# Projecting tokens 384 to 1023 of a hybrid encoder step beside the expert gathers instead of in the first stage

## The diff under test

The first stage projects tiles 0, 1, 2 and 8 only (512 tokens, in pieces of 384 and 128 columns), and its tensors shrink to these tiles. The spills of that stage go. A new class `Project` projects tokens 384 to 1023 inside `phase_experts`, as 31 beats ahead of chunk 0: 16 blocks of two pieces of 320 tokens (the first eight with the norm of q and k) and 15 rows of tiles. The picks are dealt by the share of chunk 1's cost that is spent.

```diff
+NOW = (0, 1, 2, NT - 1)
+TN = len(NOW) * P
+NOW_COLS = ((0, TC, 0), (TC, TN, SEQ))
...
-                    for k in range(KD):
-                        for c in range(NC):
-                            mm = pe.matmul(ps[:, j, c, 0:TC], w[:, j, k, :], hT[:, k, c * TC:(c + 1) * TC],
+                    for lo, hi, at in NOW_COLS:
+                        for k in range(KD):
+                            mm = pe.matmul(ps[:, j, lo:hi], w[:, j, k, :], hT[:, k, at:at + hi - lo],
                                            start=(k == 0), stop=(k == KD - 1))
...
-                for t in range(NT):
+                for n, t in enumerate(NOW):
...
-            sp.dma_start(qk_b, qk[:, :, TC:SEQ]).then_inc(spilled, 16)
-            sp.dma_start(kb_rows, kb[:, FIRST:NT - 1, :]).then_inc(spilled, 16)
-            sp.dma_start(vb_rows, vb[:, FIRST:NT - 1]).then_inc(spilled, 16)
...
+class Project:
+    W = SEQ - TC
+    HALF = W // 2
+    TILES = W // P
+    QK, BLOCKS, ROWS = 8, 16, 3 * (W // P)
...
+        for n in range(self.BLOCKS):
+            pe.wait_ge(self.w_loaded[n % 3], n // 3 * 16 + 16)
+            if n >= 2:
+                pe.wait_ge(self.evicted, n - 1)
+            for k in range(KD):
+                for c in range(2):
+                    mm = pe.matmul(ps[:, 2 * (n % 2) + c, 0:self.HALF], self.w[n % 3][:, k, :],
+                                   hT[:, k, TC + c * self.HALF:TC + (c + 1) * self.HALF], start=(k == 0), stop=(k == KD - 1))
+            mm.then_inc(self.blk_psum, 1)
+            if 1 <= n <= self.QK:
+                sums(n - 1)
+        for n in range(self.ROWS):
+            r, t = divmod(n, self.TILES)
...
+            for k in range(KD):
+                mm = pe.matmul(ps[:, 6 + n % 2, :], hT[:, k, TC + t * P:TC + (t + 1) * P], self.wr[r % 2][:, k, :],
+                               start=(k == 0), stop=(k == KD - 1))
+            mm.then_inc(self.row_psum, 1)
...
-    beats = []
+    beats = [("block", n, 9.0, 0.5, 1) for n in range(Project.BLOCKS)] + [("row", n, 7.5, 0.6, 1) for n in range(Project.ROWS)]
+    beats.append(("projected", 0, 6, 0, 0))
     for c, tiles in enumerate(CHUNKS):
         NL = len(tiles)
-        picks = [("pick", u, 0, 9.5, 4) for u in range(Dense.PICKS)] if c else []
+        start = len(beats)
         for b in range(8 * NL):
             t = tiles[b % NL]
             beats.append((("attend", c), b, 1.75 * (t + 1) + 0.5, 0.4 + 0.14 * (t + 1), 2))
-            beats += picks[b:b + 1]
...
+        if c:
+            whole, spent, mixed = sum(cost for _, _, cost, _, _ in beats[start:]), 0.0, []
+            for one in beats[start:]:
+                mixed.append(one)
+                spent += one[2]
+                picked = sum(kind == "pick" for kind, *_ in mixed)
+                mixed += [("pick", u, 0, 9.5, 4) for u in range(picked, min(Dense.PICKS, int(spent / whole * (Dense.PICKS + 1))))]
+            beats[start:] = mixed
...
         def _(pe):
+            project.tensor(pe)
             for c in range(2):
                 later[c].tensor(pe)
```

More of the change, by code:

```diff
@@ L392, in _ @@
                     dve.wait_ge(blk_psum[j], i + 2)
[L393 to L396, removed]
+                    dve.tensor_scalar(qk[:, bass.ds(i * 2 + j, 1), :].rearrange("p o t -> p (o t)"), ps[:, j, :],
+                                      bb[:, bass.ds(i * 2 + (first_blk + j), 1)], None, ALU.add).then_inc(blk_taken[j], 1)
             for r, (_, out) in enumerate(value_rows):
-                for t in range(NT):
-                    dve.wait_ge(row_psum, r * NT + t + 1)
-                    a, b = ps_row[:, (r * NT + t) % 2, :], br[:, r, :]
+                for t in range(len(NOW)):
+                    at = r * len(NOW) + t
+                    dve.wait_ge(row_psum, at + 1)
+                    a, b = ps_row[:, at % 2, :], br[:, r, :]
                     if len(out.shape) == 4:
@@ L423, in phase_values_gates_norms @@
         bg = m.sb("b_gates", [GATE_W, 1])
[L424 to L425 removed]
+        sq = m.sb("head_sq", [P, TN])
+        rs = m.sb("head_rs", [P, TN])
         tmp = m.sb("softplus", [GATE_W, T])
@@ L453, in _ @@
             sp.dma_start(io["new_logfT"], lf[0:AH, :]).then_inc(stored, 16)
-            sp.wait_ge(value_taken, NT)
-            sp.dma_start(io["new_v"], va[:, :, :]).then_inc(stored, 16)
+            sp.wait_ge(value_taken, NV)
+            sp.dma_start(io["new_v"][:, 0:FIRST, :], va[:, 0:FIRST, :]).then_inc(stored, 16)
+            sp.dma_start(io["new_v"][:, NT - 1, :], va[:, FIRST, :]).then_inc(stored, 16)
             sp.wait_ge(normed, NQ)
-            sp.dma_start(io["new_kT"], qk[:, 4:8, :]).then_inc(stored, 16)
-            sp.dma_start(q_rows, qk[:, 0:4, TC:SEQ]).then_inc(stored, 16)
-            sp.wait_ge(stored, 64)
+            for lo, hi, at in NOW_COLS:
+                sp.dma_start(io["new_kT"][:, :, at:at + hi - lo], qk[:, 4:8, lo:hi]).then_inc(stored, 16)
+            sp.wait_ge(stored, 80)
         @block.tensor
@@ L469, in _ @@
             pe.wait_ge(value_loaded, 32)
[L470 to L476, removed]
+            for t in range(NQ):
+                if t < NV:
+                    if t >= 2:
+                        pe.wait_ge(value_taken, t - 1)
+                    for k in range(KD):
+                        mm = pe.matmul(ps_v[:, t % 2, :], hT[:, k, NOW[t] * P:(NOW[t] + 1) * P], wr[:, k, :],
+                                       start=(k == 0), stop=(k == KD - 1))
+                    mm.then_inc(value_psum, 1)
                 if t < NQ:
@@ L480, in _ @@
                         pe.wait_ge(mean_ready, t)
-                    for c in range(NC):
-                        mm = pe.matmul(ps_h[:, c, 0:TC], pair_ones, sq[:, c * TC:(c + 1) * TC], start=True, stop=True)
-                    mm.then_inc(summed, 1)
+                    pe.matmul(ps_h[:, :], pair_ones, sq[:, :], start=True, stop=True).then_inc(summed, 1)
         @block.scalar
@@ L759, in scores @@
                 for n in range(NP):
-                    pe.matmul(ps_s[:, j, PAST:W], qbd[:, j, n * P:(n + 1) * P], qk[:, 4 + n, SEQ:T], start=(n == 0), stop=False)
+                    pe.matmul(ps_s[:, j, PAST:W], qbd[:, j, n * P:(n + 1) * P], qk[:, 4 + n, TC:TN], start=(n == 0), stop=False)
                 pe.matmul(ps_s[:, j, PAST:W], stream_rows[0:AH, :], negFn[:, :], start=False, stop=False)
@@ L797, in place_q @@
                     dve.tensor_copy(qbd[rows, j, :].rearrange("p (n c) -> p n c", n=NP)[:, :, hh * LS:(hh + 1) * LS],
-                                    qk[rows, 0:NP, bass.ds(i * (2 * LS) + (j * LS + SEQ), LS)]).then_inc(q_placed[j], 1)
+                                    qk[rows, 0:NP, bass.ds(i * (2 * LS) + (j * LS + TC), LS)]).then_inc(q_placed[j], 1)
             def stream(i, j, more):
@@ L927, in _, with phase_mlstm @@
             dve.wait_ge(done, 1)
-def phase_mlstm(nc, io, qk, kb, vb, rows, cols, states, hbT, ident, causalT, head_rows, qk_b, kb_rows, vb_rows):
-    TILES = (0, 1, 2, NT - 1)
+def phase_mlstm(nc, io, qk, kb, vb, rows, cols, states, hbT, ident, causalT, head_rows):
+    TILES = NOW
     NT_, NPT = len(TILES), FIRST
@@ L1055, in scores @@
                     pe.matmul(ps_a[:, t % 2, P:2 * P], sel[:, :], rows[:, 1, tok], start=True, stop=True)
-                    pe.matmul(ps_a[:, t % 2, 2 * P:3 * P], kT[:, tok], q_of(h, tok), start=True, stop=True).then_inc(a_ready, 1)
+                    pe.matmul(ps_a[:, t % 2, 2 * P:3 * P], kT[:, own_cols(t)], q_of(h, own_cols(t)), start=True, stop=True).then_inc(a_ready, 1)
                 pe.wait_ge(staged, h * 2 + 3)
@@ L1062, in _ @@
                         scores(t + 1)
-                    v = head(vb[:, TILES[t]], h)
+                    v = head(vb[:, t], h)
                     pe.wait_ge(kw_ready, h * NT_ + t + 1)
@@ L1474, with __init__, sync_w, sync_wr @@
 SIDE = 7056
+class Project:
[3 more added lines that the diff above has]
+    QK, BLOCKS, ROWS = 8, 16, 3 * (W // P)
+    def __init__(self, io, m, side, bb, ps, hT, branchT, masks, gqk, spills):
+        self.io, self.bb, self.ps, self.hT, self.gqk = io, bb, ps, hT, gqk
+        self.q_rows, self.qk_b, self.kb_rows, self.vb_rows = spills
+        self.pair_ones = masks[:, 0:P]
+        self.w = [hT[:, :, n * P:(n + 1) * P] for n in range(3)]
+        self.wr = (branchT[:, :, TC:TC + 512], side[:, 0:KD * 512].rearrange("p (k c) -> p k c", k=KD))
+        at = KD * 512
+        self.blk = side[:, at:at + 2 * self.W].rearrange("p (j t) -> p j t", j=2)
+        self.sq = side[:, at + 2 * self.W:at + 4 * self.W].rearrange("p (j t) -> p j t", j=2)
+        self.row = [branchT[:, 4 * j:4 * j + 4, 0:V1] for j in range(2)]
+        self.br = (branchT[:, 0:4, 2 * P:3 * P], branchT[:, 4:8, 2 * P:3 * P], branchT[:, 0:4, SEQ - P:SEQ])
+        self.eps = m.sb("p_eps", [P, 1])
+        one = lambda *names: (m.sem("p_" + n) for n in names)
```

(153 more changed lines are left out.)

60 lines of the change are left out of this document (28 added, 32 removed).

## The program it belongs to

```python
z = h @ w_in + b_in                       # h = rms_norm(x) * g * (1 + scale) + shift, 1024 wide
aq, ak, av, af, bq, bk, bv, bi, bf, bo, ga, gb = split(z)
qa = rms_norm(aq per head of 64) * g_qa;  ka = rms_norm(ak per head of 64) * g_ka
ha = forgetting_attention(qa, ka, av, log_sigmoid(af))      # 8 heads x 64
hb = mlstm(bq, bk, bv, bi, log_sigmoid(bf))                 # 4 heads x 128
hb = rms_norm(hb) * g_hb * sigmoid(bo)
x = x + gt1 * ((sigmoid(ga) * (ha @ w_pa) + sigmoid(gb) * (hb @ w_pb)) @ w_o)
h2 = rms_norm(x) * g_norm2 * (1 + sc2) + sh2
# PEER: 8 heads, each picks 16 of 128*128 experts by two half scores
y = sum over head, k of gate * gelu(expert_u[e] . h2) * expert_v[e]
x = x + gt2 * y
```

## Baseline

| | |
|---|---|
| median of 3 runs | 4836.98 us (4826.63 to 4850.88) |
| profiled execution | 4837.17 us, span 4835.3 us, granted TensorE clock 0.81 |
| busy: PE, DVE, ACT, POOL | 3744.2, 3088.9, 860.8, 1799.2 us |
| first expert gathers | after 1320 us of the span |
| dense experts' matmuls (line 2290), first and last start | 3232.5 and 4733.3 us |
| DMA | 1211.75 MB, mean 251 GB/s |

### Profiler output for the unedited kernel

How to read it: one execution, slowest core, us unless ns; L and a number is a source line. 1 busy time by engine, 2 the same in 40 slices (tenths; PEclk the granted TensorE clock), 3 DMA queues, 4 the chain that set the end, 5 groups by cost and what they waited for, 6 DMA issues and landing times.

```text
span 4835.3 us, 36660 instructions
## 1 busy us (share of the span) xinstructions
PE 3744.2 (77%) x11136; PEld 2123.5 (44%) x11136; DVE 3088.9 (64%) x5993; ACT 860.8 (18%) x1669; POOL 1799.2 (37%) x1567
## 2 busy tenths in 40 slices
PE   7897879967964866877846965569989989998992
PEld 2443555444542443444533534544444444444441
DVE  1122121022117888887986887768988888888887
ACT  1022100011011322112311126741100000000100
POOL 0000000000005566553103663336666666666564
PEclk9996669958985556986658976569999999999996
DMA  6101220012337888996325987679999999999997
GB/s 249 37 29 50 83 92 26 18 71 76 102 141 276 288 299 331 356 336 240 97 63 217 377 326 258 209 253 402 409 407 404 407 403 404 401 408 409 395 396 278
DMA packets 404679, 1211.75 MB, mean 251 GB/s; under 512 B 38924, under 2 KB 133260, under 8 KB 400020
## 3 DMA queue, kind: packets, MB, share of 16 engines
q0 software_dynamic: 221184, 805.40, 43.8%
q10 hardware_dynamic: 107024, 210.04, 11.7%
q1 hardware_dynamic: 76304, 194.34, 11.1%
HBM read 1143.24 MB, written 66.39 MB: 250 GB/s over the span
## 4 chain that ended last, share of the span: by engine, by line
DVE 20%; DMA 15%; PE 15%; issue 9%; POOL 8%; ACT 1%; SPq 0%; ACTq 0%; DVEq 0%; POOLq 0%
DMA expert_rows<-in_expert_u,expert_index 11%; POOL expert_rows L2555 8%; PE ps_all L1978 6%; DVE acc L2764 3%; DVE expert_rows L2748 2%; PE ps_all L2279 2%; DVE keep L2255 1%; PE ps_all L2001 1%; DMA expert_rows<-in_expert_v,expert_index 1%; PE ps_all L1646 1%; DVE half_index L2643 1%; PE ps_all L1616 1%; PE ps_all L1619 1%; DVE half_index L2640 1%; DVE hot L2660 1%
## 5 line engine op out<-in xcount | busy, mean ns | idle before, releaser
L2555 POOL DMA_INDIRECT expert_rows<-in_expert_v,expert_index x768 | 894.7, 1165 | 969.9 <-DVE acc L2764 425.9
L2555 POOL DMA_INDIRECT expert_rows<-in_expert_u,expert_index x768 | 894.2, 1164 | 593.5 <-DVE acc L2764 204.4
L2748 DVE CUSTOM_DVE_ANT_0 expert_rows<-expert_rows,h_rows_sb 128x1024 f32<-128x1024 f32 x768 | 921.9, 1223 | 170.0 <-DMA expert_rows<-in_expert_u,expert_index 161.3
L2764 DVE SCALAR_TENSOR_TENSOR acc<-expert_rows,weights,acc 128x1024 f32<-128x1024 f32 x756 | 935.7, 1290 | 22.9 <-DMA expert_rows<-in_expert_v,expert_index 20.9
L2299 PE MATMUL ps_all<-branchT,side 128*128 128x512 f32 x1536 | 722.0, 622 | 104.1 <-DVE side L2264 97.9
L2290 PE MATMUL ps_all<-hT,branchT 128*128 128x384 f32 x2048 | 696.0, 494 | 48.6 <-ACT side L2238 35.0
L2290 PEld LDWEIGHTS ps_all<-hT,branchT 128*128 128x128 f32 x2048 | 394.1, 193 | 359.3 <-issue 126.9
L2299 PEld LDWEIGHTS ps_all<-branchT,side 128*128 128x128 f32 x1536 | 302.4, 199 | 481.9 <-issue 333.2
L1978 PE MATMUL ps_all<-hT,side 128*128 128x384 f32 x1152 | 400.2, 506 | 69.6 <-ACT hT L2059 20.9
L1978 PEld LDWEIGHTS ps_all<-hT,side 128*128 128x128 f32 x1152 | 226.2, 198 | 232.1 <-ACT hT L2059 21.5
L2279 PE MATMUL ps_all<-keep 128*128 128x128 f32 x768 | 171.5, 410 | 134.1 <-DVE keep L2255 76.3
(11 more groups left out here) (380 smaller groups left out, 4513.1 us busy)
## 6 DMA issues: line engine op xcount, KB each, us to landing
branchT<-in_expert_uT ACTq DMA_DIRECT2D x128, 512.0 KB, 7.4
branchT<-in_expert_vj ACTq DMA_DIRECT2D x128, 512.0 KB, 9.6
w_mod_ring<-in_w_mod SPq DMA_DIRECT2D x12, 2048.0 KB, 10.3
gate_rows<-branchT ACTq DMA_DIRECT2D x12, 2048.0 KB, 11.2
keep<-gate_rows ACTq DMA_DIRECT2D x32, 768.0 KB, 12.3
side<-in_w_blk SPq DMA_DIRECT2D x40, 512.0 KB, 7.0
expert_rows<-in_expert_u,expert_index POOLq DMA_INDIRECT x768, 12.7
expert_rows<-in_expert_v,expert_index POOLq DMA_INDIRECT x768, 11.6
```

The source lines that it names most:

```text
L2555: pool.indirect_dma_start(rows[:, r % ROWS, :], None, io[table], bass.IndirectOffsetOnAxis(ap=eidx[:, q % 3, k:k + 1], axis=0)).then_inc(r ...
L2748: dve.tensor_tensor_reduce(rows[:, r % ROWS, :], rows[:, r % ROWS, :], h2[:, :], 1.0, 0.0, ALU.mult, ALU.add, dot[:, j, k:k + 1]).then_inc ...
L2764: dve.scalar_tensor_tensor(own, rows[:, r % ROWS, :], wgt[:, j, k:k + 1], own, ALU.mult, ALU.add).then_inc(row_used, 1)
```

## Timing with the edit

New time over old: 0.9965, so close to no change.

The changed kernel takes 4818.22 us (median of 17 runs, 4806.64 to 4836.71) against 4836.98 us of the kernel before in its 17 runs: ratio 0.9965, 95% interval 0.9955 to 0.9975. It is faster by 0.35%, or 17 to 19 us.

The account below looks back on a forecast made before the run. TensorE was taken to pace the projections in their old place, gather halves the moved ones, and full DMA the dense stretch. 4837 - 225 + 288 - 68 - 40 = 4792, put at 4785 us, range 4705 to 4865.

Parts of the forecast that it names:

- the first stage: Projections before the gathers: a block falls from 15.8 to about 8.8 us, so gathers start about 225 us earlier.
- the moved work: Projections moved beside the gathers take some 9.6 halves at 30 us, so all later side work starts 288 us later.
- the tail: Behind the last expert about 25 us remain instead of 85, and dense groups run a little faster: 68 us back.
- the picks: Where bunched, 36 gathers took 240 us at DMA 0.41; spread, they overlap better with TensorE and gathers: 40 us back.
- The work on TensorE: Matmuls of the moved projections, beside the gathers: about 255 us of TensorE, priced by their rows in the kernel before.
- The 7 us: New work fills some of the first halves' waiting, so the forecast was put at 4785 us instead of 4792.
- The way to the slower side: Projection beats hold VectorE in fixed order, halves take 51 us: 200 us added, about 4985 us; slower by over 0.5% 0.16.

## Looking back

### Why the prediction was right in its direction and too large in its size

The forecast was 4785 us (4705 to 4865), faster by 52 us; measured were 4818.22 us, faster by 17 to 19 us (ratio 0.9965, 0.9955 to 0.9975). A half is a step of 16 gathers with their work on VectorE; the side work is dealt to the halves in one fixed order, now with the moved projections ahead of chunk 0 (attention to scores of tiles 3 to 5) and chunk 1 (tiles 6 and 7), and with the dense experts last. Four terms made up the forecast: the first stage, the moved work, the tail and the picks.

- **Main cause of the outcome.** Projecting 640 tokens less in the first stage lets the first gather go at 1213.2 us instead of 1466.5, 253 us earlier. With the moved work left out the kernel took 4625.92 us, 210 us less than before, with its gathers starting 220 us earlier: that gain is real. The moved projections give nearly all of it back. They stand ahead of all other side work: 352 us pass from the first gather to the first attention matmul of the later tiles, where before none passed, and the whole changed kernel takes 192 us more than without them. What is left is 19 us.
- **The picks: forecast 40 us back, measured none. This is the step that failed.** The 24 picks are the choice of experts for the dense tiles, on VectorE; before, they stood bunched at the start of chunk 1. The low DMA share there (0.41) was read as time that spreading them could save. With the picks bunched again the changed kernel took 4818.11 us, the same. By its table of costs `side_beats` ends chunk 1 in half 44 and leaves 15 dense groups behind the last half with either order. VectorE was busy 0.80 of the chunk spread and 0.83 bunched, in 680 and 671 us, and what the attention part wins in gathers, the merge part loses. No run spread the picks in the kernel before, so this is shown for the changed kernel alone.
- **The first stage: forecast 225 us, in the trace 253.** Right in mechanism, too small: eight blocks took 57.4 and 58.7 us (7.2 and 7.3 us a block), where 8.8 with a wait for weights had been assumed.
- **The moved work: forecast 288 us (9.6 halves of 30 us), in the trace about 317.** The halves of gathers, not TensorE's matmuls, pace it: with seven eighths of the moved matmuls left out, the stretch was 346 us for 352 and the kernel took 4810.53 us. The steady part came as forecast, 9.3 halves at 30.3 us. The forecast lacked the start: 65 us pass between the first gather and the first that reads `expert_v`. The kernel before has such a start too (1466.5 to 1529.5), with chunk 0 beside it; now the moved work stands there. Of the 358 us by which chunk 0 starts later, counted from the first gather, chunk 0 gives 41 back by being shorter; that it gives them back for this reason is not shown. With the projections dealt to half as many halves the stretch was 307 us, TensorE was busy 255 us of it, and the kernel took 4791.4 us: halving the steps is worth 27 us of the 192, and in what is left TensorE is busy most of the time. No run had both fewer halves and fewer matmuls, or the projections at another place in the order.
- **The work on TensorE** was put at about 255 us "by the same rows", which give 246 (640 of 1152 columns of 252.8 us, and 106); the moved blocks and rows measured 257. It did not matter, as this work did not set the stretch.
- **The tail: forecast 68 us back, in the trace 95, and otherwise divided.** As forecast, dense groups are left over when the gathers end, and TensorE runs them alone for 171 us at clock 1.00. But the forecast took 60 us from the end (85 less 25) and 8 from faster groups. Behind the last dense matmul 35 us remain instead of 79, which gives 43; the dense experts take 1472 us instead of 1524, which gives 52.
- **The 7 us** for waiting in the first halves that the new work would fill: no run shows them, and the first 65 us cost time instead.
- **The sum.** With the picks and the 7 us at nothing the forecast's terms give 4832. The first stage and the tail gave 28 and 27 us more, the moved work took 29 more, and chunk 1 and the gates took about 23 that the forecast did not have and that no run explains: 4829 against a profiled 4826. That the other misses nearly cancel is luck; each is larger than the whole measured gain.
- **The way to the slower side**, halves of 51 us in the projection (4985 us), did not happen; they took 30.3 us.

The order of a stretch bears on a rule of the Trainium skill, Perfetto Trace Analysis, section Optimization Strategy: where the most contended engine changes between regimes, interleaving them may improve the time. This case's trace agrees only in part: TensorE's and the DMA's work do overlap in the new stretch (PE busy 263 of 352 us, DMA 0.94), yet the kernel gains 0.35%.

### What to carry to other kernels

When work is dealt to the steps of another stream from a fixed list, work put at the head costs all the steps it is dealt to, even when the engine that does it has little to do: count the steps, multiply by the time of a step, and see what is left when the stream runs out. Dealing it to fewer steps helps only until the engine's own work is the limit: half the steps took the stretch from 352 to 307 us, at 255 us of TensorE. A hole in one engine's row is worth nothing until the trace shows that the work behind it ends the kernel; moving other work out of the hole can just move the hole. And price a move by leaving the moved work out once: here taking it away from its old place was worth 210 us, and doing it in the new one cost 192.

### What the runs showed of the hardware

Two DMA streams, gathered rows of 4 KB and dense weights, held 407 GB/s over 600 us of the changed kernel and 402 over 1441 us of the one with the tighter dealing, on the one core in use. The Trainium skill, DMA: Bandwidth & Descriptors, section Specifications, has a limit of about 358 GB/s for HBM for each core, a stack's 716 GB/s divided by its two cores; here, with one core in use, the measurement is higher and decides.

A switch of ScalarE's function table cost 1.28 us, with nothing visible ahead of it or behind it. ScalarE in the kernel with one eighth of the moved matmuls, in order of time (start, length, line):

```profile
1257.30 1.28 ACT L1620 ACT_TABLE_LOAD   x1
1258.59 0.79 ACT L1620 ACTIVATE side<-ps_all,p_eps 128x640 f32<-128x640 f32 x1
1259.40 1.28 ACT L1623 ACT_TABLE_LOAD   x1
1260.70 0.74 ACT L1623 ACTIVATE side<-side 128x640 f32<-128x640 f32 x1
```

The next activation starts 1.29 or 1.30 us after the load does, and the second load starts 0.02 us after the activation before it ends. The Trainium skill, ScalarE: Activation LUTs, section What ACT_TABLE_LOAD costs, has 1283 ns for the load, with which this agrees, and another 1380 ns of drain with each switch, which these rows do not show.
